# One core, a two-layer hybrid decoder step: the input projections in another order, latents turned and keys expanded between them, values, page indices, cache gathers and latent queries at other places, and the softmax bias taken straight from a minimum

## The diff under test

Nothing is computed differently except the softmax bias. The edits:

- The slabs of w_in are stored in the order xa, gc, ub, ga, gb, so `project` 2 and 3 are now gc, 4 and 5 ub, 6 and 7 ga, 8 and 9 gb. The gate matmuls stand behind m = 3, where m = 5 was.
- The latents are turned behind m = 5, into banks 4 to 7, and the keys expanded behind m = 7, also in banks 4 to 7, all eight without a wait between them.
- On DVE the product z is taken as soon as m = 4 and 5 are there (`gated`), CKT and KRT are copied right behind it, ahead of the scans and of mixer B's convolution; the products with ga and gb come last. The page indices are computed before the xa copies.
- The transpose of the states and the values of tiles 0 and 1 stand in the query loop between `turn_q(3)` and `turn_q(4)`, values 2 and 3 behind it; ACT copies two of the four values. `latent_q` stands behind `scores(1)`, ahead of the loop. ACT executes one tiny exponential ahead of its value copies.
- Gather u > 0 waits for the attention's step 3u (`pv_made`).
- The stored queries of the prompt are multiplied by -SCALE when they are copied, the mask is turned in sign, and DVE takes a minimum, which is the bias of the exponential (scale -1); L1110 is gone.
- Q lies where the buffers of mixer A and B begin, so ACT's first copy of Q waits for `st_ready`; cqT lies in catT.

```diff
@@ gpsimd
                 for u in range(KVS_RING):
+                    if u > 0:
+                        pool.wait_ge(pv_made, count(l, pv_made, 3 * u))
                     gather(u)
@@ scalar
+                for m in range(6, 8):
+                    fm_copy(m)
+                for h in range(NH):
+                    act.wait_ge(kn_made, count(l, kn_made, h + 1))
+                    act.activation(KT[0:NOPE, h, :], PS[64 * (h % 2):64 * (h % 2) + NOPE, 4 + h // 2, :], ACT.Copy).then_inc(kn_taken, 1)
+                for m in range(8, 10):
+                    fm_copy(m)
...
+                act.wait_ge(st_made, count(l, st_made, 1))
+                act.activation(ST2, PS[0:NST, 1, 0:2 * P], ACT.Copy).then_inc(st_taken, 1)
                 qt_copy(4)
...
+                own.link(act.activation(warm[:, 0:1], warm[:, 1:2], ACT.Exp))
+                for t in range(2, 4):
+                    act.wait_ge(v_made, count(l, v_made, t + 1))
+                    act.activation(V[:, t, :], PS[:, 2 + t, :], ACT.Copy).then_inc(v_act, 1)
...
-                    act.wait_ge(nm_ready, count(l, nm_ready, i + 1))
+                    act.wait_ge(s_taken, count(l, s_taken, i + 1))
@@ vector
+                def gated(j):
...
+                    dve.tensor_tensor(z_pad[:, j, 2:2 + HALF], z_pad[:, j, 2:2 + HALF], PS[:, j, 0:HALF], ALU.mult)
...
+                gated(0)
                 dve.wait_ge(mult_ready, count(l, mult_ready, 1))
                 own.link(dve.tensor_tensor(SI[:, :, 0:600], SI[:, :, 0:600], U[:, :, 0:600], ALU.mult))
+                gated(1)
+
+                for t in range(TILES):
+                    r = rows(t)
+                    dve.wait_ge(kt_made, count(l, kt_made, t + 1))
+                    dve.tensor_copy(CKT[:, cols(t)], PS[:, 6 + t % 2, 0:r])
+                    dve.tensor_copy(KRT[:, cols(t)], PS[0:ROPE, 6 + t % 2, P:P + r]).then_inc(ckt_ready, 1)
...
                     dve.tensor_tensor_reduce(out=S2[:, i % 3, 0:nk], in0=PS[:, i % 3, 0:nk], in1=mask[:, SEQ - nk:SEQ], scale=1.0,
-                                             scalar=-3e38, op0=ALU.add, op1=ALU.max, accum_out=MX[:, i % 3:i % 3 + 1]
+                                             scalar=3e38, op0=ALU.add, op1=ALU.min, accum_out=NM[:, i % 3:i % 3 + 1]
                                              ).then_inc(s_taken, 1)
-                    dve.wait_ge(s_taken, count(l, s_taken, i + 1))
-                    dve.tensor_scalar(NM[:, i % 3:i % 3 + 1], MX[:, i % 3:i % 3 + 1], -SCALE, None, ALU.mult).then_inc(nm_ready, 1)
@@ tensor
+                def values_of(t):
+                    pe.matmul(PS[:, (6, 7, 4, 5)[t], :], CKT[:, cols(t)], w_uv[:, :], start=True, stop=True).then_inc(v_made, 1)
+
                 pe.wait_ge(uq_loaded, count(l, uq_loaded, 16))
+                pe.wait_ge(kn_taken, count(l, kn_taken, NH))
                 queries(0)
+                pe.wait_ge(fm_act, count(l, fm_act, 6))
                 for t in range(TILES):
                     if t + 1 < TILES:
                         queries(t + 1)
+                    else:
+                        pe.wait_ge(st_ready, count(l, st_ready, 1))
+                        for j in range(2):
+                            ins = pe.transpose(PS[0:NST, 1, P * j:P * j + P], ST[:, j, :], ident)
+                        ins.then_inc(st_made, 1)
+                        values_of(0)
+                        values_of(1)
                     turn_q(t)
...
                 scores(0)
                 scores(1)
+                pe.wait_ge(v_dve, count(l, v_dve, 2))
+                latent_q()
+                pe.wait_ge(v_act, count(l, v_act, 2))
```

More of the change, by code:

```diff
@@ L271, in build @@
         PT = v3(take(TILES * 416), TILES)
-        cqT = v3(take(2 * NTOK), 2)
-        Q = v3(take(2 * 768), 2)
+        cqT = catT[:, 4:6, :]
         at[0] = 0
@@ L699, in fm_copy @@
                         act.activation(seg_z(z_pad, j, 2, NS), v3(PS[:, 2 + m % 2, SEQ - HALF:HALF], NB), ACT.Copy).then_inc(fm_act, 1)
-                for m in range(2, 6):
+                for m in range(2, 4):
                     fm_copy(m)
@@ L714, in _ @@
                 act.activation(U[:, :, 0:600], SR[:, :, 0:600], ACT.Tanh, scale=-1.0).then_inc(expa_ready, 1)
-                for m in range(6, 8):
-                    fm_copy(m)
                 act.wait_ge(mult2_ready, count(l, mult2_ready, 1))
@@ L727, in qt_copy @@
                     src = v3(PS[0:QK, 2, :], 4)[:, :, 0:rows(t)]
-                    dst = QTp[:, 0:4, cols(t)] if t < 4 else QTs[:, 0:4, :]
-                    act.activation(dst, src, ACT.Copy).then_inc(qt_act, 1)
+                    if t < 4:
+                        act.activation(QTp[:, 0:4, cols(t)], src, ACT.Copy, scale=-SCALE).then_inc(qt_act, 1)
+                    else:
+                        act.activation(QTs[:, 0:4, :], src, ACT.Copy).then_inc(qt_act, 1)
+                act.wait_ge(st_ready, count(l, st_ready, 1))
                 for t in range(TILES):
@@ L1023, in _ @@
                                                           op0=ALU.mult, op1=ALU.add))
-                    own(dve.tensor_tensor(catT[:, 2 + j, 0:SEQ], catT[:, 2 + j, 0:SEQ], ZC[:, j, 0:SEQ], ALU.mult))
-                    own(dve.tensor_tensor(v3(catT[:, 2 + j, SEQ:NTOK], NB), v3(catT[:, 2 + j, SEQ:NTOK], NB),
-                                          seg_z(ZC, j, 0, NS), ALU.mult))
-                for t in range(TILES):
-                    r = rows(t)
-                    dve.wait_ge(kt_made, count(l, kt_made, t + 1))
-                    dve.tensor_copy(CKT[:, cols(t)], PS[:, 2 + t % 2, 0:r])
-                    dve.tensor_copy(KRT[:, cols(t)], PS[0:ROPE, 2 + t % 2, P:P + r]).then_inc(ckt_ready, 1)
+                    own(dve.tensor_copy(ST[:, j, ST_S:ST_S + 2], z_pad[:, j, SEQ:SEQ + 2]))
+                    own(dve.tensor_copy(v3(ST[:, j, ST_S + 2:NST], NB), seg_z(z_pad, j, NS, 2)))
+                own.settle()
+                dve.sem_inc(st_ready, 1)
+                dve.wait_ge(ckt_ready, count(l, ckt_ready, TILES))
+                dve.tensor_copy(KT[NOPE:QK, :, :], KRT[:, 0:SEQ].unsqueeze(1).to_broadcast([ROPE, NH, SEQ])).then_inc(kr_ready, 1)
+                for m, src in [(0, XC), (2, ZC)]:
+                    for j in range(2):
+                        dve.wait_ge(fm_act, count(l, fm_act, 3 + m + j))
+                        own(dve.tensor_tensor(catT[:, m + j, 0:SEQ], catT[:, m + j, 0:SEQ], src[:, j, 0:SEQ], ALU.mult))
+                        own(dve.tensor_tensor(v3(catT[:, m + j, SEQ:NTOK], NB), v3(catT[:, m + j, SEQ:NTOK], NB),
+                                              seg_a(XC, j, 0, NS) if m == 0 else seg_z(ZC, j, 0, NS), ALU.mult))
                 def qt_copy(t):
@@ L1465, in project @@
                     ins.then_inc(fm_made, 1)
-                for m in range(6):
+                for m in range(4):
                     project(m)
@@ L1601, in _ @@
                         turn_o(i // NH - 1)
-                    if i == 1:
-                        latent_q()
                 weigh(4 * NH - 1)
@@ L1917 @@
     w_in[:, :, 1, 0:KC * 160] = w[..., 1536:1696].reshape(L, P, KC * 160)
-    for s in range(5):
-        w_in[:, :, 2 + s] = w[..., 256 * s:256 * s + 256].reshape(L, P, SLAB)
+    for i, s in enumerate([0, 3, 4, 1, 2]):
+        w_in[:, :, 2 + i] = w[..., 256 * s:256 * s + 256].reshape(L, P, SLAB)
     arr["w_in"] = w_in
```

136 lines of the change are left out of this document (59 added, 77 removed).

## What the kernel has to compute

```python
proj = einsum('btd,dn->btn', x, w_in)            # 1024 -> 1696 columns
xa, ga, gb, gc, ub, cq, ckv, kr = split(proj)    # 256 each, ckv 128, kr 32
ya = rglru(causal_dwconv(xa)) * gelu(ga)         # mixer A: gates, scan over time
z = gc * ub
yb = gb * causal_dwconv(z)                       # mixer B
q = rms_norm(cq) @ w_uq                          # mixer C: 8 heads of 64 + 32 (rotary)
ckv = rms_norm(ckv); kr = rope(kr)
# prompt: causal softmax attention on keys (ckv @ w_uk, kr) and values (ckv @ w_uv)
# samples: the same with 4096 cached rows each, fetched by a page table,
#          scored in the 128-wide latent space (q @ w_uk^T against cached ckv)
y = concat([ya, yb, yc]) @ w_out
```

## Where the time went without the edit

| what | value |
|---|---|
| median of the runs | 1355.44 us |
| the profiled execution, its own time | 1368.12 us |
| its span, first to last instruction | 1366.3 us |
| PE busy | 1167.0 us, 85% of the span |
| DVE, ACT, POOL busy | 549.7, 289.7, 113.1 us |
| mean granted PE clock | 0.903 of full speed |

### Profiler output for the unedited kernel

One profiled execution on the slowest core, in us unless ns is written; L12 is line 12 of the kernel. 1 busy time (PEld: TensorE's weight loads), 2 busy tenths in 40 slices (PEclk: granted clock), 3 DMA queues, 4 the chain that ended last, 5 costly groups with the idle time before them and its releaser, 6 DMA issues.

```text
span 1366.3 us, 20144 instructions
## 1 busy us (share of the span) xinstructions
PE 1167.0 (85%) x8164; PEld 911.6 (67%) x8164; DVE 549.7 (40%) x1166; ACT 289.7 (21%) x590; POOL 113.1 (8%) x123
## 2 busy tenths in 40 slices
PE   4999779699999399999499977878999948999960
PEld 4877457466788388888287754755678838888840
DVE  0226546677244311111373354666733441111118
ACT  1213233233200111111121314313330111111110
POOL 0000020122001200000300002012200030000020
PEclk9999869799998599999799988889999868999985
DMA  9490060246702579998851002423671065999954
GB/s 339 152 355 28 0 205 7 78 160 208 278 1 76 202 262 361 364 366 310 303 164 38 0 0 91 121 78 103 218 276 50 0 231 209 357 371 363 367 184 139
DMA packets 72235, 253.29 MB, mean 185 GB/s; under 512 B 9333, under 2 KB 27489, under 8 KB 60641
## 3 DMA queue, kind: packets, MB, share of 16 engines
q1 hardware_dynamic: 54512, 189.10, 38.3%
q0 software_dynamic: 16288, 61.09, 13.2%
q10 hardware_dynamic: 1360, 2.05, 0.5%
HBM read 203.52 MB, written 52.49 MB: 187 GB/s over the span
## 4 chain that ended last, share of the span: by engine, by line
PE 81%; DVE 8%; issue 4%; DMA 3%; ACT 2%; another core or an unknown queue 1%; POOL 0%; SPq 0%; DVEq 0%; ACTq 0%
PE PS L1801 17%; PE PS L1464 11%; PE PS L1808 8%; PE PS L1728 7%; PE PS L1618 7%; PE PS L1653 4%; PE PS L1417 4%; PE PS L1551 3%; PE PS L1568 3%; PE PS L1502 2%; PE PS L1793 2%; PE PS L1636 2%; PE PS L1559 2%; PE PS L1740 2%; DVE arena L1126 1%
## 5 line engine op out<-in xcount | busy, mean ns | idle before, releaser
L1801 PEld LDWEIGHTS PS<-arena,ring 128*128 128x128 f32 x2048 | 237.1, 194 | 18.1 <-issue 18.1
L1801 PE MATMUL PS<-arena,ring 128*128 128x128 f32 x2048 | 237.9, 278 | 3.6 <-DVE arena L1333 3.6
L1464 PE MATMUL PS<-xt_mem,ring 128*128 128x288 f32 x640 | 156.1, 406 | 0.0
L1464 PEld LDWEIGHTS PS<-xt_mem,ring 128*128 128x128 f32 x640 | 121.3, 190 | 33.9 <-issue 0.8
L1808 PE MATMUL PS<-ring,arena 128*128 128x512 f32 x256 | 114.8, 592 | 0.0
L1337 DVE TENSOR_TENSOR arena<-arena,PS 128x256 f32<-128x256 f32 x32 | 13.5, 421 | 226.8 <-ACT arena L859 226.8
L1618 PE MATMUL PS<-arena 32*64 32x512 f32 x1024 | 78.6, 683 | 14.7 <-DVE arena L1126 14.7
L595 POOL DMA_INDIRECT ring<-in_cache,idx_i x48 | 45.2, 941 | 453.8 <-DVE idx_i L1082 344.2
L1808 PEld LDWEIGHTS PS<-ring,arena 128*128 128x128 f32 x256 | 46.4, 191 | 46.9 <-issue 46.9
L1126 DVE STREAM_TRANSPOSE arena<-ring 128x1280 f32<-128x1280 f32 x48 | 69.3, 1487 | 14.8 <-DMA ring<-in_cache,idx_i 13.1
L859 ACT ACTIVATE arena<-PS 128x256 f32<-128x256 f32 x32 | 12.3, 384 | 264.9 <-PE PS L1801 264.9
(11 more groups left out here) (297 smaller groups left out, 1601.4 us busy)
## 6 DMA issues: line engine op xcount, KB each, us to landing
ring<-in_w_gate SPq DMA_DIRECT2D x32, 1024.0 KB, 6.7
ring<-in_w_up SPq DMA_DIRECT2D x32, 1024.0 KB, 8.8
ring<-in_w_down SPq DMA_DIRECT2D x32, 1024.0 KB, 8.6
arena<-xs SPq DMA_DIRECT2D x32, 512.0 KB, 9.2
ys<-arena SPq DMA_DIRECT2D x32, 512.0 KB, 8.9
ring<-in_w_in SPq DMA_DIRECT2D x14, 1024.0 KB, 17.2
xs<-zero SPq DMA_DIRECT2D x1, 12288.0 KB, 40.6
ys<-zero SPq DMA_DIRECT2D x1, 4096.0 KB, 51.5
```

The costliest lines, as they stand in the source:

```text
L1464: ins = pe.matmul(PS[:, bank, 0:n], w[:, c, P * j:P * j + P], xT[:, c, lo:lo + n], start=(c == 0), stop=(c == KC - 1))
L1801: ins = pe.matmul(PS[:, 2 + q, C * n:C * n + C], w[:, c, P * (n % 2):P * (n % 2) + P], XET[:, q, c, :], start=(c == 0), stop=(c == KC - 1))
```

## Forecast, written ahead of the run

PE bounds the kernel (81% of the chain), through idle time and its low clock. Stages sum to 89.7 us a layer, gaining 23.5 and 18.9, together 42.4: 1355.4 - 42.4 = 1313 us, 8 in 10 within 1301 to 1330.

## Timing with the edit

The kernel now needs 3.1% less time.

| | before | after |
|---|---|---|
| median of the runs beside each other | 1356.49 us (1351.85 to 1360.25, 4 runs) | 1313.62 us (1312.26 to 1315.39, 4 runs) |
| ratio | | 0.9693, 95% interval 0.9673 to 0.9712 |
| profiled execution, span | 1368.12, 1366.3 us | 1315.39, 1313.6 us |
| PE busy; mean granted clock | 1167.0 us; 0.903 | 1141.4 us; 0.917 |

The forecast was 1313, with 1301 to 1330 for 8 in 10. The two profiled executions lie 52.7 us apart, the medians 42.9.

What follows compares the result with a forecast made beforehand.

Steps and rivals of the forecast that it cites:

- The front: Latents' transposes through queries, keys, values: gates 15.6 us earlier bring DVE's chain forward; transposes go from 10.81 to 4.5 us.
- The wait of "about 2 us": PE's idle time at the latents' transposes: about 2 us instead of 1.07 + 5.53.
- The clock's price there: Loss if PE's clock falls in the gap at the latents' transposes: 1.7 us taken, between 0 and 5.4.
- From there through the first twelve steps: Behind values and states: 4.02 us to first turned probabilities becomes 0.5; 25.51 for twelve steps with `latent_q` becomes 18.0.
- signs of being wrong: PEclk below 1.00 in projections 6, 7; unexplained PE wait over 3 us; twelve steps near 18; DVE waiting for gathered rows.
- all at full clock: Rival: no clock fall at the latents, `latent_q` 1.8 us, no stall, twelve steps 12.1; 1302 us, chance 15%.
- Low clock and stall: Rival: both remain in the first twelve attention steps, which cost 25.5 and 22.8 us as before; 1325 us, chance 24%.
- The stall: PE idle 3.5 us in first attention steps, starting at SP's first copy with nine gathers in flight; 1.8 taken as remaining.
- What `latent_q` was worth: Work of 3.67 us at 1.2 GHz, forecast 2.7 (1.8 to 3.7), covering what is left of the 4.02 wait.
- The slower rival: PE stays at 1.2 GHz through the whole prompt attention, last twenty steps 64.2 us; 1375 us, chance 3%.
- The twenty last steps: Last twenty attention steps, 40.11 us before: 39.6 after, 0.5 gained because L1110 goes.
- The gathers late: Rival: gathers land too late and DVE's transposes of cached rows wait, up to 8.2 us a layer; 1329 us, chance 2%.

Runs made afterwards that it cites:

- c6: c3 with the old projection order as well (gates behind the sixth, gated inputs last, DVE's scans ahead of them): 1323.98 us, ratio 0.9774.
- c3: Changed kernel with the latents' transposes, their copies and the keys behind all ten projections: 1311.46 us.
- a1: Changed kernel with a layer's nine first gathers issued at once, none waiting for the attention: 1313.63 us.
- c4: Changed kernel with the bias in two steps, a second small DVE instruction between the minimum and the Exp: 1316.56 us.
- a2: Changed kernel with all nine first gathers held until the attention's first step, then issued at once: 1312.70 us.
- c2: Changed kernel without the small early Exp that loads ACT's table ahead of the value copies: 1311.79 us.
- b1: Kernel before with only the gathers spread, gather u waiting for attention step 3u: 1356.92 us.
- b2: Kernel before with SP's 19 copies of the latent queries held until attention step 16, gathers still in a burst: 1353.77 us.
- c5: Changed kernel with `latent_q` back in the loop, behind the second attention step: 1336.69 us, ratio 0.9848.
- c1: Changed kernel with its tail undone: values and states behind the query loop, no early table load, `latent_q` in the attention loop: 1330.78 us, ratio 0.9836.
- d3: Changed kernel with an early Sigmoid table load, the turned-O copy behind a later Exp, and the latents' transposes spread between projections: 1290.26 us, ratio 0.9522.

## Looking back

### Why the prediction was right, and where it was not

**The front: right, and for the reason given.** It derived the latents' earlier start from the gates, which come 15.6 us earlier with DVE's chain behind them; c6 against c3 shows that this is worth 11 to 12.5 us, and c3 that the latents' place between the projections adds little, 1.7 us a layer by the stages and nothing in the median. The wait of "about 2 us" is 2.28; the transposes take 4.95 for the forecast 4.5. The clock's price there, taken as 1.7 between 0 and 5.4, was 0 in layer 0 and 1.7 in layer 1; of the 14 layers profiled with this front one lost nothing, twelve 1.6 to 1.7 and one 3.2. Queries 16.79 for 17.4, keys 3.58 for 3.9, values and states 4.44 for 4.1.

**From there through the first twelve steps: the sum right, its parts wrong.** Forecast 0.5 + 18.0 = 18.5 us with `latent_q`; measured 2.62 + 11.00 = 13.6 in layer 0 and 2.63 + 17.60 = 20.2 in layer 1, 16.9 on average. I had taken 13.5 for the twelve steps as a middle between 12.1 and 18.3. There is no middle: the steps run at one clock or the other, and the forecast is a mean over two outcomes that each layer takes by itself. The whole attention took 53.5 us in both layers of a1, 60.5 and 60.7 in those of c4, and one of each (53.5 and 60.1) in the changed kernel, a2 and c2. Two of the prediction's signs of being wrong came, both in layer 1 alone: 0.90 in projections 6 and 7, and twelve steps of 17.60 us. The case "all at full clock" (1302) had 15%: a1's profiled execution, 1306.00, is it for both attentions, though the clock still fell ahead of the queries. "Low clock and stall" at 1325 is, without the stall, c4's 1324.37 with both layers low.

**The stall: the step that failed.** The prediction gave it 3.5 us a layer, took 1.8 as remaining, and put the difference down to the spread gathers. It is gone in the profile of the changed kernel, but b1 and b2 are without it and gain nothing, and a1 and a2 bring the burst back without any loss. I had read a cost off one execution, and one 12 us above the median, which was a warning in the data. That 42.4 us came so near the measured 42.9 is luck in this part. The stages' sum before, 221.8 us for both layers, held 7.0 of a stall that a usual execution need not have; yet b2's profile, 1358.22 us without the stall, has 221.5, because its first attention ran low for longer (69.92 us), and b1's, 1351.24 us, has 214.0. Taking the difference to the median as lying elsewhere was right: against b1 and b2, 9.7 of the 12.7 us lie between the layers and behind them.

**What `latent_q` was worth: missed.** I priced the place of `latent_q` by its cover, under 2 us. c5 puts 21 to 23 us on it, nearly all by the clock. The slower rival named that mechanism and a condition, some 40 low microseconds a layer; c5 has 42 in one layer. What kept the changed kernel from it is where it happens to put 2 us of work, which the prediction did not see.

**The twenty last steps**: 39.79 and 39.81 for 39.6. The saved L1110 is at most a small term (c4). **The gathers late**: no wait of DVE for cached rows appeared at the start of the sampled part. Behind it DVE waits for rows of the memory slots that are filled again, 14.3 us in all, against 13.1 before. **The range**: 1301 to 1330 held the result; the five variants that keep the tail and the order of the projections (a1, a2, c2, c3, c4) lie at 1311.5 to 1316.6.

**Still open.** Tail (17) and order (11 to 12.5) make 30 of 43 us, if the two add up; they were taken away in different kernels, whose clock fell at different places. The other 13 I did not separate: the keys ahead of the queries without bank waits, the early page indices, the bias and the clock at the queries. Two profiles say what kind of time it is. b1 is the kernel before with spread gathers, c1 the changed kernel without its tail, and 22.1 us lie between the two profiled executions. From the first gate matmul to the first score, both layers, b1 and then c1 (which has two projections more in here, 15.6 us):

```profile
99.26:178.86 79.60, 66.95 (x271) 43.25 (x270) 45.06 (x99) 27.82 (x56) 0.00 (x0) 0.94 0.09 27
750.70:831.73 81.03, 68.80 (x271) 43.84 (x270) 45.05 (x99) 27.83 (x56) 0.00 (x0) 0.92 0.00 1
```

```profile
84.77:171.87 87.10, 80.82 (x336) 55.34 (x334) 43.22 (x95) 31.43 (x62) 1.47 (x1) 0.98 0.29 94
726.33:813.73 87.40, 80.92 (x335) 55.32 (x334) 43.26 (x95) 31.52 (x62) 0.97 (x1) 0.98 0.03 8
```

PE's idle time is 6.4 and 5.8 us shorter, about the 6.1 a layer that c6 puts on the order. What is left is almost all clock: 1.7 and 3.5 us of busy time here, and 5.2 us in the two attentions, beside 1.1 us of idle time there. Which of the edits keeps the clock up is not shown.

### What to carry to other kernels

Two microseconds of independent PE work in another place can cost ten times as much by the clock: in c5 the attentions took 18.5 and 12.1 us more than at full clock. Before moving such work into a loop, see whether it is what stands between a wait and a chain of short steps. Ask of every term which execution it was read from, and compare stages only at the same granted clock: two layers of one kernel differed by 6.6 us with the same instructions. Where an early step is moved to hide a wait, look for the place where the wait is gone (d3), not for another place to have it (c3).

### What was not expected of the hardware

The granted clock stayed at 0.51 for 42 us of the attention while PE was busy for 41.68 of them (c5), and the same stage read 1.00 or 0.52 in the two layers of one execution of the changed kernel. In the one profiled execution of the kernel before, PE stood idle for 3.5 us in each layer, shortly after the first of SP's small copies was issued into a burst of gathers. The profiles with either moved away do not have it, nor has a2, where both meet; no median moved, and what it was stays open.
